# Two input tiles' low digits move from GpSimd to VectorE, and the rotary halves move ahead of two tiles on GpSimd

**Profiler page.** The page is one execution under the profiler, slowest core; times in us unless marked ns, Lnnn a source line. Parts: engine busy times, 40 slices in busy tenths (PEclk is TensorE's granted clock), DMA queues, the critical chain, the costliest instruction groups (busy, mean ns, idle before and its releaser), DMA issues.

```text
span 1439.3 us, 20133 instructions
## 1 busy us (share of the span) xinstructions
PE 1413.8 (98%) x8416; PEld 1189.6 (83%) x8416; DVE 1091.7 (76%) x1326; ACT 815.6 (57%) x998; POOL 289.3 (20%) x109
## 2 busy tenths in 40 slices
PE   7999999999999999999999999999999999999997
PEld 5788889888877788888889788588888888888886
DVE  5337667999952365859999769878989857589988
ACT  4465636666445553647666356656666326277662
POOL 4599150000029695310000000000000005000000
PEclk9999999999999999999999999999999999999999
DMA  8833436555546642445656443305565453156551
GB/s 308 303 119 120 146 119 232 205 210 194 182 147 234 214 149 88 155 169 212 228 182 211 156 169 107 135 23 212 205 221 189 152 205 118 40 209 222 203 196 67
DMA packets 121226, 250.28 MB, mean 174 GB/s; under 512 B 15040, under 2 KB 27056, under 8 KB 121008
## 3 DMA queue, kind: packets, MB, share of 16 engines
q1 hardware_dynamic: 120872, 248.90, 49.3%
q10 hardware_dynamic: 264, 0.10, 0.0%
HBM read 247.94 MB, written 1.05 MB: 173 GB/s over the span
## 4 chain that ended last, share of the span: by engine, by line
PE 90%; DVE 6%; ACT 1%; POOL 1%; issue 1%; DMA 0%; DVEq 0%
PE psum L522 86%; PE psum L529 4%; POOL w_lo L1283 1%; DVE w_lo L1283 1%; DVE x L1477 1%; DVE x L2983 1%; DVE big L2977 1%; DVE s_lo L1441 0%; DMA work<-in_norm_mix 0%; DVE rows L1788 0%; ACT s_hi L1329 0%; ACT w_hi_rows L1263 0%; ACT work L1342 0%; DVE tiny L3026 0%; DVE ht_lo L1762 0%
## 5 line engine op out<-in xcount | busy, mean ns | idle before, releaser
L522 PE MATMUL psum<-ht_hi,w_lo 128*128 128x256 f32 x960 | 279.6, 291 | 1.4 <-issue 1.1
L522 PE MATMUL psum<-w_lo,ht_hi 128*128 128x512 f32 (+1 forms) x576 | 222.5, 390 | 0.6 <-DVE w_lo L1283 0.6
L522 PEld LDWEIGHTS psum<-ht_hi,w_lo 128*128 128x128 f32 x960 | 180.3, 188 | 9.9 <-issue 8.2
L522 PEld LDWEIGHTS psum<-w_lo,ht_hi 128*128 128x128 f32 x576 | 108.5, 189 | 21.7 <-DVE w_lo L1283 1.0
L522 PE MATMUL psum<-ht_lo,w_hi_tmp 128*128 128x256 f32 x448 | 125.3, 280 | 0.0
L522 PE MATMUL psum<-ht_lo,w_hi_rows 128*128 128x256 f32 x448 | 125.2, 279 | 0.0
L522 PE MATMUL psum<-ht_hi,w_hi_tmp 128*128 128x256 f32 x448 | 125.1, 279 | 0.0
L522 PE MATMUL psum<-ht_hi,w_hi_rows 128*128 128x256 f32 x448 | 125.0, 279 | 0.0
L1283 POOL TENSOR_TENSOR w_lo<-ring,w_hi_work 128x2048 fp32r<-128x2048 f32 x12 | 57.4, 4787 | 247.8 <-ACT w_hi_work L1263 247.8
L1310 ACT ACTIVATE w_hi_work<-ring 128x2048 fp32r<-128x2048 f32 x28 | 53.6, 1915 | 66.7 <-DMA ring<-in_w_ff 34.1
L522 PEld LDWEIGHTS psum<-ht_lo,w_hi_tmp 128*128 128x128 f32 x448 | 85.4, 191 | 5.8 <-issue 5.7
(11 more groups left out here) (443 smaller groups left out, 3936.7 us busy)
## 6 DMA issues: line engine op xcount, KB each, us to landing
ring<-in_w_ff SPq DMA_DIRECT2D x32, 2048.0 KB, 8.1
ring<-in_mlp_w SPq DMA_DIRECT2D x32, 2048.0 KB, 8.4
ring<-in_w_in SPq DMA_DIRECT2D x19, 2048.0 KB, 7.8
ring<-in_w_out SPq DMA_DIRECT2D x4, 2048.0 KB, 7.8
ring<-in_w_ple_gate SPq DMA_DIRECT2D x4, 2048.0 KB, 7.8
ring<-in_sb_ssm_w_in SPq DMA_DIRECT2D x4, 2048.0 KB, 8.1
ring<-in_dsa_w_in SPq DMA_DIRECT2D x3, 2048.0 KB, 9.0
ring<-in_w_up_nsa SPq DMA_DIRECT2D x2, 2048.0 KB, 8.0
```

What stands on the lines that cost most here:

```text
L522: ins = pe.matmul(o, lhsT, rhs, start=start, stop=stop)
```

**Timings so far.**

| what | value |
|---|---|
| median of 2 runs | 1440.46 us (1439.89 to 1441.04) |
| the profiled execution's own time | 1441.09 us |
| its span | 1439.3 us |
| TensorE busy | 1413.8 us, 98% of the span |
| VectorE busy | 1091.7 us, 76% |
| ScalarE busy | 815.6 us, 57% |
| GpSimd busy | 289.3 us, 20% |
| granted TensorE clock, mean | 0.998 |
| chain that ended last | TensorE 90%, VectorE 6%, ScalarE 1%, GpSimd 1% |
| a subtraction of 128x2048 on GpSimd (12 in one group) | 4787 ns in the mean |
| a subtraction of 128x2048 on VectorE (28 in one group) | 2293 ns in the mean |

**Computes.**

```python
def first_block(x, ...):
    for i in range(DEPTH):                      # DEPTH = 2
        h = rmsnorm(x, norm_mix[i])
        z = h @ w_in[i]                         # 256 x 1024 @ 1024 x 5400
        (q_a, kc, vc, ks_, vs_, kw, vw, g_nsa, rq, rk, rv, rg, merge_a, merge_b) = split_cols(z, IN_SPLITS)
        y_a = nsa_mixer(q_a, kc, vc, ks_, vs_, kw, vw, g_nsa, ...) @ w_up_nsa[i]
        y_b = retention(rq, rk, rv, rg) @ w_up_ret[i]
        ...

def rope(x, pos):
    half = x.shape[-1] // 2
    ...
    x1 = x[..., :half]
    x2 = x[..., half:]
    return concatenate([x1 * cos - x2 * sin, x1 * sin + x2 * cos], axis=-1)
```

**Patch.** VectorE makes the low digits of `in5` and `in6` in both layers: `in5` behind the gating of the compressed hidden rows, ahead of the first maxima, and `in6` behind the first maxima. GpSimd stops at `in4`, does both rotary halves without other work in between, and then goes on with `in7` to `in10` and the output tiles.

```diff
-POOL_SPLITS = [f"in{c}" for c in range(N_IN)] + ["out0", "out1", "dso0", "dso1"]
+POOL_SPLITS = [f"in{c}" for c in range(N_IN) if c not in (5, 6)] + ["out0", "out1", "dso0", "dso1"]
...
         tt(hidT.rearrange("p k h (r m) -> p (k h) r m", r=4), bc(b[:, 0:P].rearrange("p (n m) -> p n m", m=32), 2, 4),
            bc(he.rearrange("p (n m) -> p n m", m=32), 2, 4), ALU.mult).then_inc(st.up(aux_.saved), 1)
+        lower_split(st, dve, TILES, SPLITS, "in5")
         dve.wait_ge(const_in.sem, 16)
         maxima(0)
+        lower_split(st, dve, TILES, SPLITS, "in6")
         dve.wait_ge(gates_ready.sem, st.at(gates_ready, 1))
         probabilities(0)
...
     def pool_layer(pool, st):
-        for c in range(0 if st.where.layer else 1, 7):
+        for c in range(0 if st.where.layer else 1, 5):
...
             if a == 0:
-                lower_split(st, pool, TILES, SPLITS, "in7")
-                lower_split(st, pool, TILES, SPLITS, "in8")
                 pool.wait_ge(pool_step.sem, st.at(pool_step, st.count[pool_step]))
-        for name in [f"in{c}" for c in range(9, N_IN)] + ["out0", "out1"]:
+        for name in [f"in{c}" for c in range(7, N_IN)] + ["out0", "out1"]:
             lower_split(st, pool, TILES, SPLITS, name)
```

**Predicted.** TensorE, busy for 98% of the span, was taken to bound the kernel; the terms summed to within 0.6 us of zero over two layers, giving 1440.3 us, with a range of 1438.8 to 1442.0.

**After the run.** The kernel now needs 1.3% more time.

The changed kernel takes 1459.38 us in the median of 7 runs (1457.9 to 1463.5), against 1441.08 us for the kernel before (6 runs). The ratio is 1.0134, with a 95% interval of 1.0121 to 1.0148: 18.3 us slower. The profiled execution has a span of 1457.6 us.

A forecast was written before the change was run, and what follows sets the result against it.

The forecast's parts named there:

- The prediction's sum: Whole kernel, two layers: the change in time comes to within 0.6 us of zero.
- tile seven: GpSimd's input tile seven, after the rotary halves: starts at 101 us, ends near 110.3, where it ended at 110.6 before.
- the rotary halves would end 30 us earlier: GpSimd, first layer: rotary halves begin near 79.3 us and end near 101 rather than 131.5.
- VectorE's 2.9 us wait: VectorE's wait for the rotary goes, but TensorE's transposes pace what follows, so TensorE gains nothing there.
- The rival that was named: GpSimd's rotary and VectorE's maxima and subtractions slow down; probabilities or tile seven 2 us late per layer, 1444.5 us; no separate chance.
- VectorE's added 9.2 us per layer: Four subtractions per layer, 18.4 us on GpSimd, become 9.2 us on VectorE, which has idle room for them.

**Why the prediction was wrong.**

**The main cause.** The change brought GpSimd's two subtractions for `in9` forward, from 131.5 us to 124.0 us in the first layer. There they lie over the two VectorE products that make the second batch of probabilities. Each of these products reads two operands in SBUF, and each ended only after the GpSimd instruction that had begun before it. They took 4.46 and 6.54 us instead of 0.48 and 2.79. TensorE needs the probabilities at once and stood still for 6.55 us, then ran at half clock for some 5 us; the same happened in the second layer. With a single wait added that holds `in9` back until the probabilities are done, the kernel took 1442.25 us instead of 1459.38, no different from the kernel before within 0.3%. With the same two subtractions cut into four pieces each and begun at the same time, it took 1443.40 us.

**The sum.** Chunk 9 begins on TensorE 9.56 us later in the first layer. These are its first matmuls before and after the change:

```profile
139.51 0.47 PE L522 MATMUL psum<-w_hi_work,ht_lo 128*128 128x512 f32 x1
...
149.07 0.48 PE L522 MATMUL psum<-w_hi_work,ht_lo 128*128 128x512 f32 x1
```

Of the 9.56 us, some 6.7 are the wait, 2.4 the half clock, and 0.46 an earlier slip at chunk 7. Twice that is 19.1 us, but the span grew by 18.3, and the nearness of the two is in part chance. VectorE's rows are 9.6 us late at 333.6 us of the kernel before, 10.4 at 378.3, 19.6 from 547.1 to 790.0, and 18.2 at 924.8. So the second layer added 9.2 us, about as much as the first; 0.8 us more was lost between the two, and 1.4 us was won back after them, by what is not known.

**The step that failed.** The prediction's sum was "within 0.6 us of zero", because nothing on VectorE's chain would move by much. To get there it followed GpSimd until tile seven was done, found it on time, and stopped. It saw that the rotary halves would end 30 us earlier, found that the end of VectorE's 2.9 us wait for them gains nothing, and put all that GpSimd would start earlier behind tile seven at nothing, without a reason. That term measured about 9 us in each layer, the wait and the half clock together. Once the rotary halves are out of the way, `in9` is held only by ScalarE's high digits, which are ready at 124.0 us, just as VectorE's probabilities begin. The trace of the kernel before showed that moment: there these digits were ready at 123.5 us, 8 us before GpSimd came to them.

```profile
121.59 1.91 ACT L1263 ACTIVATE w_hi_work<-ring 128x2048 fp32r<-128x2048 f32 x1
```

An engine that runs ahead starts its next long instruction somewhere else, and that place was never looked at.

**The price of a collision was in the trace of the kernel before.** VectorE's 128x512 subtraction at 113.66 us took 2.06 us there, where 0.69 is usual for the shape. The pair of 128x256 products at 116.57 took 4.78 us, where other operations of the shape take 0.42 each. These are its timeline rows, with GpSimd's two subtractions for `in8` beside them:

```profile
110.58 4.59 POOL L1283 TENSOR_TENSOR w_lo<-ring,w_hi_zb 128x2048 fp32r<-128x2048 f32 x1
113.66 2.06 DVE L1788 TENSOR_TENSOR work<-work,tiny 128x512 f32<-128x512 f32 x1
115.12 5.07 POOL L1283 TENSOR_TENSOR w_lo<-ring,w_hi_scr 128x2048 fp32r<-128x2048 f32 x1
116.57 4.78 DVE L1788 TENSOR_TENSOR work<-work,const 128x256 f32<-128x256 f32 x2 [0.85 <-ACT work L1663]
```

The first begins inside a GpSimd subtraction that ends at 115.17 and is done 0.55 us behind it; the pair begins inside one that ends at 120.19 and is done 1.2 us behind it. The Trainium skill states this as a rule ("SBUF — State Buffer", section "Who interferes with whom"): a VectorE instruction with two SBUF inputs and a GpSimd instruction that reads SBUF contend for a shared port, and whichever starts first keeps it for its whole length. The runs here agree at two lengths. Behind a 4.63 us subtraction the 128x8 product took 4.46 us, and behind a 1.28 us piece, with the subtraction cut in four, 1.13 us.

**The rival that was named had the right engines and the wrong place and size.** The prediction's way to slower was that the rotary halves and VectorE's maxima and subtractions slow each other at 80 to 96 us, for 2 us per layer. That stage did show it, mildly: VectorE's subtractions for `in6` took 2.73 and 2.82 us instead of 2.29, and two of GpSimd's rotary instructions 2.78 us instead of 0.73. Tile seven ended at 111.74 us instead of the 110.3 forecast, TensorE waited 0.2 us for it, and this is the slip of 0.46 us at chunk 7. The first probabilities came in time.

**What held.** VectorE's added 9.2 us per layer cost nothing that can be measured. With the second rotary half put back and VectorE keeping both tiles, the kernel took 1441.17 us, a ratio of 0.9995 (0.9975 to 1.0015). TensorE gained nothing from the earlier rotary halves, as forecast: with `in9` held back the change is worth nothing that can be measured. In the median it then stands 1.5 us above the kernel before, and 2.7 us with `in9` in pieces. In both, TensorE still waits the 0.2 us for tile seven, and with the second rotary half put back it does not (0.4 us above); whether that is the reason is not shown.

**What to carry to other kernels.**

When a change lets an engine run ahead, write down when each of its next instructions will start, up to the point where something else holds it, and see what those lie over. Here, GpSimd instructions of several microseconds had to stay away from the two-operand SBUF work of VectorE that TensorE was waiting for: a wait that places them took back 17 of the 18 us, and cutting them into short pieces 16. Look for VectorE instructions that take far longer than others of the same shape: in these traces blocked time shows as duration, not as idle time.

**What the runs showed of the hardware.**

A VectorE product of 128x8 took 4.46 us behind one GpSimd subtraction of 4.63 us, 26 times the 0.17 us that it took when that subtraction was held back. Instructions that read one operand from PSUM, or reduce a single operand, were not held up in the changed kernel: a 128x1024 operation on PSUM took 1.23 us at 107.73 us, beside GpSimd's subtraction for `in7`, and 1.22 us at 144.35 us, with GpSimd idle, and a reduction of 128x512 took 0.69 us at 113.40 us, beside `in8`, and 0.69 us at 121.97 us, with GpSimd idle. Of TensorE's clock: behind a wait of 6.55 us the matmuls resumed at 1.2 GHz at 135.3 us, and the granted clock was 0.92 in the mean of 140 to 142 us.
